# Index keys and latent projections in front of the matrix-memory heads

## The edit

The index keys and the three latent projections are computed after the output gates (oc) and before the first head, one behind the other. The split of the last latent weights, the copy of the keys and the copies of the latents move with them on ScalarE and VectorE. The order of the banks changes accordingly.

```diff
 def product_order():
     out += [(f"oc{m}", "outgate_ready", m + 6) for m in range(4)]
+    out += [("kidx", "kidx_ready", 1)] + [(f"cl{n}", "craw_ready", n + 1) for n in range(3)]
     for h in range(4):
...
-        out += [(f"cl{h - 1}", "craw_ready", h) if h else ("kidx", "kidx_ready", 1)]
         out += [(f"num{h}", "hC_ready", h + 1), (f"den{h}", "den_read", h + 1)]
 # TensorE
             for m in range(4):
                 project(f"oc{m}", f"w_oc{m // 2}", m % 2)
+            pe.wait_ge(sem("few_lo_ready"), 2)
+            b = begin("kidx")
+            triple(b[0:32, :], 8, lambda j: (wki_hi[:, j, :], wki_lo[:, j, :]), lambda j: (hT_hi[:, j, :], hT_lo[:, j, :]))
+            for n in range(3):
+                project(f"cl{n}", f"w_cl{n // 2}", n % 2)
...
                     mean_square(h - 1)
-                if h == 0:
-                    pe.wait_ge(sem("few_lo_ready"), 2)
-                    b = begin("kidx")
-                    triple(...)
-                else:
-                    project(f"cl{h - 1}", f"w_cl{(h - 1) // 2}", (h - 1) % 2)
                 b = begin(f"num{h}")
 # ScalarE
             split_hi("w_cl0")
+            split_hi("w_cl1")
+            b = done(act, "kidx")
+            for q in range(4):
+                ins = A(kidxT[32 * q:32 * q + 32, :], b[0:32, :], ACT.Copy)
+            ins.then_inc(sem("kidx_ready"), 1)
...
-                if h == 0:
-                    split_hi("w_cl1")
-                    b = done(act, "kidx")
-                    ...
 # VectorE
+            split_lo("w_cl1")
+            for n in range(3):
+                latent(n)
             for h in range(4):
...
                 v.tensor_tensor(hC, b[:, :], hD, ALU.mult).then_inc(sem("hC_ready"), 1)
-                if h == 0:
-                    split_lo("w_cl1")
-                else:
-                    latent(h - 1)
```

More of the change, by code:

```diff
@@ L1021, in _ @@
                     mean_square(h - 1)
-                if h == 0:
-                    pe.wait_ge(sem("few_lo_ready"), 2)
-                    b = begin("kidx")
-                    triple(b[0:32, :], 8, lambda j: (wki_hi[:, j, :], wki_lo[:, j, :]),
-                           lambda j: (hT_hi[:, j, :], hT_lo[:, j, :]))
-                else:
-                    project(f"cl{h - 1}", f"w_cl{(h - 1) // 2}", (h - 1) % 2)
                 b = begin(f"num{h}")
@@ L1493, in _ @@
                     split_hi("wgE0")
-                if h == 0:
-                    split_hi("w_cl1")
-                    b = done(act, "kidx")
-                    for q in range(4):
-                        ins = A(kidxT[32 * q:32 * q + 32, :], b[0:32, :], ACT.Copy)
-                    ins.then_inc(sem("kidx_ready"), 1)
             root_c(3)
```

## The program it belongs to

```python
(qa, ka, va, ga, a_lr, cq, ckv, k_idx, w_idx,
 qc, kc, vc, ic, fc, oc, gates) = jnp.split(h @ w_in, split_points, axis=-1)
# branch B: latents cq (256 columns), ckv (128), index keys k_idx (32)
ob = _dsa(_rms(cq, dsa_norm_q), _rms(ckv, dsa_norm_kv), k_idx, w_idx, ...)
# branch C: 4 heads, q and k of 64, v of 128
#   num = (q.k * w) v,  den = sum(q.k * w),  h = num / max(|den|, exp(-m))
o_c = _mlstm(qc, kc, vc, i_pre, log_f)
yc = (_head_rms(o_c, mlstm_norm) * jax.nn.sigmoid(oc)) @ w_up_c
```

## Where the time went without the edit

| | |
|---|---|
| median of 3 runs | 1497.98 us (1493.9 to 1504.7) |
| the profiled execution | 1498.96 us, span 1497.2 us |
| busy share of the span | PE 89%, PEld 68%, DVE 71%, ACT 52%, POOL 29% |
| chain that ended last | PE 56%, DVE 16%, DMA 15%, ACT 5% |

### Profiler output for the unedited kernel

How to read it: one execution, slowest core, us unless ns; L and a number is a source line. 1 busy time by engine, 2 the same in 40 slices (tenths; PEclk the granted TensorE clock), 3 DMA queues, 4 the chain that set the end, 5 groups by cost and what they waited for, 6 DMA issues and landing times.

```text
span 1497.2 us, 19390 instructions
## 1 busy us (share of the span) xinstructions
PE 1333.6 (89%) x6386; PEld 1020.1 (68%) x6386; DVE 1057.2 (71%) x1299; ACT 778.9 (52%) x950; POOL 439.0 (29%) x323
## 2 busy tenths in 40 slices
PE   4888789888788979998977799999999999999984
PEld 2686679455445547787964678888788888887841
DVE  1549682475699654544448688988888989998927
ACT  3613331423324444222131588888888888888811
POOL 1100010001141000000000356666766666666610
PEclk9998989788899989999989899999999999999997
DMA  8332212002123605334132799999999999999855
GB/s 295 108 120 99 91 57 70 28 15 78 39 88 104 206 1 183 95 103 155 36 127 92 257 371 397 397 396 383 371 355 383 363 350 358 357 362 356 314 222 225
DMA packets 126585, 314.57 MB, mean 210 GB/s; under 512 B 24197, under 2 KB 61386, under 8 KB 118090
## 3 DMA queue, kind: packets, MB, share of 16 engines
q1 hardware_dynamic: 108250, 288.73, 53.4%
q0 software_dynamic: 18288, 25.21, 4.7%
HBM read 316.49 MB, written 38.80 MB: 237 GB/s over the span
## 4 chain that ended last, share of the span: by engine, by line
PE 56%; DVE 16%; DMA 15%; ACT 5%; issue 5%; POOL 2%; SPq 1%; POOLq 0%; DVEq 0%; ACTq 0%
PE bank L893 13%; PE bank L1259 8%; DMA arena<-h_dram,tok_of 7%; PE bank L1287 7%; PE bank L898 6%; PE bank L1263 4%; DMA ring<-in_exp_w_up 4%; PE bank L1246 3%; DVE arena L2013 2%; DVE top L2012 2%; POOL tok_of L774 1%; DMA ring<-in_w_in 1%; DMA arena<-in_ada_w 1%; PE bank L1192 1%; PE bank L1136 1%
## 5 line engine op out<-in xcount | busy, mean ns | idle before, releaser
L2257 DVE TENSOR_TENSOR ring_parts<-ring,arena_parts 128x2048 fp32r<-128x2048 f32 x186 | 423.5, 2289 | 58.4 <-ACT arena_parts L1618 57.5
L1618 ACT ACTIVATE arena_parts<-ring 128x2048 fp32r<-128x2048 f32 x186 | 356.2, 1930 | 46.5 <-DMA ring<-in_exp_w_up 44.5
L1259 PE MATMUL bank<-arena_parts,oTA_parts 128*128 128x512 f32 x496 | 199.9, 403 | 2.5 <-DVE oTC_parts L2272 1.5
L1259 PE MATMUL bank<-arena_parts,oTC_parts 128*128 128x512 f32 x496 | 194.4, 392 | 0.0
L1287 PE MATMUL bank<-arena_parts,oTB_parts 128*128 128x512 f32 x496 | 160.5, 405 | 5.1 <-DVE ring_parts L2257 5.1
L893 PE MATMUL bank<-hT_parts,ring_parts 128*128 128x512 f32 x344 | 148.1, 431 | 7.8 <-ACT arena L1541 3.7
L788 POOL DMA_INDIRECT y_dram<-arena,row_of x62 | 96.6, 1558 | 171.6 <-ACT arena L1645 168.8
L762 POOL DMA_INDIRECT arena<-h_dram,tok_of x63 | 128.8, 2045 | 56.2 <-POOL tok_of L774 52.7
L893 PE MATMUL bank<-x_parts,ring_parts 128*128 128x512 f32 x344 | 140.3, 408 | 0.0
L1263 PE MATMUL bank<-ring_parts,oTA_parts 128*128 128x512 f32 x496 | 133.5, 391 | 0.0
L774 POOL COPY tok_of<-toks 128x1 int32 (+1 forms) x63 | 121.3, 1926 | 28.0 <-DVE toks L2249 16.4
(11 more groups left out here) (416 smaller groups left out, 2242.0 us busy)
## 6 DMA issues: line engine op xcount, KB each, us to landing
ring<-in_exp_w_gate SPq DMA_DIRECT2D x124, 512.0 KB, 5.2
ring<-in_exp_w_up SPq DMA_DIRECT2D x124, 512.0 KB, 9.5
ring<-in_exp_w_down SPq DMA_DIRECT2D x62, 1024.0 KB
ring<-in_w_in SPq DMA_DIRECT2D x25, 1024.0 KB, 5.5
ring<-in_ada_w SPq DMA_DIRECT2D x16, 1024.0 KB, 5.7
arena<-y_dram SPq DMA_DIRECT2D x8, 1536.0 KB, 9.8
arena<-in_ada_w SPq DMA_DIRECT2D x4, 2048.0 KB, 17.0
x<-in_x SPq DMA_DIRECT2D x2, 2048.0 KB, 12.5
```

The source lines that it names most:

```text
L1259: mm(out_gu, t[c][:, tile_cols(4 * k + j)], hi[:, :, j, :], start=(k == 0 and j == 0 and x_ == 0), stop=False)
L1618: A(w_hi[c][k], w_raw[c][k], ACT.Copy).then_inc(sem("gu_hi_ready" if k < 2 else "down_hi_ready"), 1)
L2257: v.tensor_tensor(w_lo[c][k], w_raw[c][k], w_hi[c][k].bitcast(F32), ALU.subtract).then_inc(sem("gu_lo_ready" if k < 2 else "down_lo_ready" ...
```

## A guess before measuring

The prediction took the heads as a chain of alternating TensorE and VectorE, VectorE nearly the limit behind head 0. Cost 23.3 minus return 18.9 gave 4.4 us more on 1498: about 1502.5 us, range 1496 to 1511.

## On the chip

The kernel now needs 0.59% more time.

| | before | after |
|---|---|---|
| median | 1500.08 us (8 runs) | 1510.34 us (8 runs) |
| ratio | | 1.0059, 95% interval 1.003 to 1.0088 |
| profiled execution, span | 1498.96 us, 1497.2 us | 1511.23 us, 1509.5 us |
| busy share of the span | PE 89%, DVE 71%, ACT 52% | PE 89%, DVE 70%, ACT 52% |
| chain that ended last | PE 56%, DVE 16%, DMA 15% | PE 53%, DVE 18%, DMA 16% |

The account below looks back on a forecast made before the run.

Parts of the forecast that it names:

- Four bare products and a wait for the key weights: In front of the heads: four projections of 5.44 us wholly on the chain, plus 1.5 us waiting for key weights; cost 23.3 us.
- Head 0 gives back its key product: In head 0: the index-key product leaves the chain between scores and numerator, 6.04 + about 1.81 = 7.9 us returned.
- worst case: In each head: TensorE without filler idles, gets the lower clock, heads take 20 us or more, ending near 1516 us; slower-by-over-1% chance 0.08.
- Head 0 gives back the split of the last latent weights: In head 0: that split and the wait before it leave the chain, 1.71 + 1.22 = 2.9 us returned.
- The heads behind it give back 8.1 us: Heads after head 0: denominator waits 5.7 us, two latent copies 1.4, last score product's bank wait 1.0 returned.
- Nothing behind the heads starts earlier: Behind the heads: no work starts sooner, since it waits for the last head's gated output; no gain counted.
- The return: All time the heads were to give back: 7.9 + 2.9 + 5.7 + 1.4 + 1.0 = 18.9 us.

## Looking back

### Why the prediction was right, and where its sum was off

The stage is read from the start of the last output-gate sigmoid to the start of the last head's output multiply: 85.09 us before, 94.81 after. A head's output is the multiply with which VectorE makes numerator over denominator; a period is the time from one head's output to the next.

The main cause of the loss: in front of the heads the three latent projections stand bare on the chain, 3 x 5.44 = 16.3 us, while inside heads 1 to 3 they cost nothing, because most of their time is time in which the numerator would wait for its PSUM bank, and TensorE's clock is higher with them. With the latents alone moved in front the stage grew by 14.9 us (ratio 1.0116), with the key product alone by 0.4 us (ratio 0.9985). With the four products cut from 24 matmuls to 3 the stage fell by 12.6 us where they stood in front and by 1.3 us where they stood in the heads. There the three periods even grew, by 2.3 us: the numerators began 5.4 us sooner in all, but numerators and denominators took 7.7 us longer at the lower clock (in head 1 a granted 0.63 instead of 1.00).

The direction was right, a small loss: 4.4 us were predicted, the stage lost 9.7, and the interval of the whole kernel's ratio puts the loss at 4.5 to 13.2 us. The time, 1510.34 us, lies only 0.7 us inside the stated 1496 to 1511; 2.1 us of its distance to 1502.5 are the kernel before, 1500.08 us in eight runs where three had given 1497.98. Step by step:

- Four bare products and a wait for the key weights, 23.3 us: right. The first head starts 23.66 us later against the last output gate. The reason given was another: that VectorE's first step of a head stands behind the latent copies. The step waited, 0.36 us, for the first broadcast, which stands behind the projections on TensorE itself.
- Head 0 gives back its key product, 7.9 us: too much. Its output came 5.30 us sooner. Without that filler the numerator began straight behind the scores at a lower clock, and numerator and denominator took 4.57 + 2.55 us instead of 2.16 + 2.17: 2.8 us lost. The prediction had the lower clock only as its worst case, in all heads.
- Head 0 gives back the split of the last latent weights, 2.9 us: the size came, by luck. From the output's start to VectorE's first step of the next head it was 3.54 us before and 0.72 after, 2.82 less. But the chain of the kernel before ran there through ScalarE, through the high part of these weights (1.04 us) and the four copies of the index keys (2.3 us), for which the prediction had no term. With the latents and their split moved and the copies of the keys left in place, VectorE's first step came after 0.72 us as well, but then VectorE waited 2.79 us for ScalarE, and the first period was 19.87 us instead of 17.44.
- The heads behind it give back 8.1 us, in waits for the denominator, copies and a bank: 5.82 came. This term was also reasoned wrongly. The prediction had the wait go because the projection leaves TensorE. It went because a head has nine products instead of ten, so that the numerator no longer takes the bank of its own head's first broadcast and can start with the first weight tile. A matmul of one column put in the projection's place brought the periods back from 17.44, 17.44 and 19.25 us to 19.88, 20.17 and 21.24. The prediction followed the bank of the last score product and not that of the numerator.
- Of the missing 2.3 us, 1.8 are the last head's: with TensorE off the chain, ScalarE's split of the gate weights, which ran there before too, came onto the chain. Made in front, it gave back 1.82 us of the stage.
- The worst case, TensorE at the lower clock and heads of 20 us or more, stayed away by luck. The clock did fall, to a granted 0.60 to 0.53 over TensorE's waits and numerators in heads 1 to 3, but the numerator's early start, which the prediction had not seen, took TensorE off the chain. With the one-column matmul, which undoes that start, the heads took the 20 us of the worst case and the stage 100.37 us.
- Nothing behind the heads starts earlier: right. From the last head's output to the first split of expert weights it took 469.8 us before and 468.4 after.

The return was mis-sized, 13.9 us instead of 18.9, not the cost. What stays open is what the heads would take with the numerator's bank freed and the projections in place, that is with the clock held up; no run had both. That the expert stretch was longer in the profiled execution of the kernel after, 616.0 us against 609.1, is also not explained.

### What to carry to other kernels

Before work is taken out of a stage, ask what the stage would do in its place: here a projection lay in a hole that the numerator could not use, because its PSUM bank came back only with VectorE's last weight tile, although VectorE had read that bank for the last time 3.0 us before (head 2, both in the kernel before and with the projections cut). Where outputs go round a fixed set of banks, adding or dropping one product moves every later wait, so count back by the number of banks for each product, and look at which signal gives the bank back. A filler product can be worth its time for the clock that it holds up, so price the removal with the products behind it at both clocks. When the limit passes to another engine, look for that engine's old work that was covered until then, like the split in the last head.

### What the runs showed of the hardware

TensorE's clock fell while the engine was busy without a gap. Its granted clock after, over head 0: the two broadcasts (operands of 4 partitions), the scores (64 partitions), the first part of the numerator; the numbers are the stretch, its length and busy time in us, the matmuls, the granted clock, and the DMA share and GB/s:

```profile
287.70:289.60 1.90, 1.90 (x6) 1.00 0.00 0
289.60:292.70 3.10, 3.10 (x10) 0.74 0.00 0
292.70:294.40 1.70, 1.70 (x2) 0.50 0.00 0
```

0.50 is the lower of the two levels, 1.2 GHz, against 2.4 at 1.00; the numerator at 4.57 us against 2.16 agrees with that. The Trainium skill, "TensorE: Matmul & The Clock Gate", Part 1, has the clock follow how busy TensorE is. This trace agrees for the two levels, but here the clock fell in stretches that were busy throughout, and the measurement decides: matmuls back to back on 4 and 64 partitions came before the fall. That the few partitions are its cause no run shows. What stood next behind the scores of head 0 ran slow, whatever it was: the first 16 matmuls of the key product took 6.04 us there before the change, and 5.43 with the latents alone moved. In front, behind the output gates, the same 16 took 3.90 us, at a granted 1.00.
